# Hybrid attention and expert layer: second half's attention moved ahead of second routing, tables made on the chip, two loads reordered

## What was changed

On TensorE all of the second half's attention and its output projection now come ahead of the second router group's scores and ahead of the first mix; steps of VectorE and ScalarE are moved to match. Two score steps are cut in halves around other work. The `wo` slots are used from the fifth gather on (`FEW` 8 to 4). The identity, the pair-sum matrix, the index row and the distance tables are made on GpSimd instead of loaded; the sliding window's keys are loaded once and doubled on the chip. The sums of squares begin before the third key split. The loads of the norm weights and of the second half of the peer keys stand behind router weights.

```diff
-FEW, LATER = 8, (0, 1, 2, 3, 8, 4, 5, 6, 7)
+FEW, LATER = 4, (0, 1, 2, 3, 8, 4, 5, 6, 7)
...
...
# SyncE: loads
-            load(small[:, :], w["small"], small_in)
...
-            for k in range(KD):
-                load(w_q[:, k, :], w["w_q"][k], q_in[k])
+            for k in range(KD // 2):
+                load(w_q[:, 2 * k:2 * k + 2, :], w["w_q"][k].rearrange("p (a d) -> p a d", a=2), q_in[k])
...
-            load(dist_raw, w["tabs"], tabs_in)
...
-            load(keys[:, :, :, :], w["keys"].rearrange("p (h c n) -> p h c n", h=2 * PAIRS, c=2), keys_in)
+            load(keys[:, 0:PAIRS], w["keys"][0].rearrange("p (h c n) -> p h c n", h=PAIRS, c=2), keys_in)
...
-            load(gains[:, :, :], w["gains"].rearrange("p (a c) -> p a c", a=2), gains_in)
             for i in range(PAIRS):
                 if i == 0:
                     sp.wait_ge(S["q_made"], 1)
                 if i == 2:
+                    load(gains[:, :, :], w["gains"].rearrange("p (a c) -> p a c", a=2), gains_in)
                     sp.wait_ge(S["hid_made"], 1)
                 load(wq[i], w["wq"][i].rearrange("p (k c) -> p k c", k=KD), wq_in[i])
+            load(keys[:, PAIRS:], w["keys"][1].rearrange("p (h c n) -> p h c n", h=PAIRS, c=2), keys_late_in)
...
...
# TensorE
+            scores(4, 0, 2)
             turn_h(0)
-            pe.wait_ge(keys_in, 16)
-            scores(4)
+            scores(4, 1, 2)
             peer_queries(0, 0)
             pe.wait_ge(S["oT_kept"], 2)
             sum_h(0)
             turn_queries(0, 0)
-            scores(5)
+            scores(5, 0, 2)
+            pe.wait_ge(keys_in, 16)
             peer_scores(0, 0)
+            scores(5, 1, 2)
             send_h(0)
             turn(6)
             turn(7)
             weigh(3)
-            peer_queries(0, 1)
+            peer_queries(0, 1, (0,))
             turn(8)
             turn(9)
+            peer_queries(0, 1, (1,))
+            turn(10)
+            turn(11)
+            weigh(4)
+            pe.wait_ge(S["scores_left"], 1)
+            project_out(1, PAIRS)
+            project_out(1, PAIRS + 1)
+            weigh(5)
+            weigh_compressed(1)
+            project_out(1, PAIRS + 2)
+            project_out(1, PAIRS + 3)
+            for b in range(PAIRS):
+                project_out(1, b)
             turn_queries(0, 1)
             peer_scores(0, 1)
-            weigh(4)
             start_mix(0)
-            turn(10)
             for n in range(TILES):
                 mix(n)
-                if n == 0:
-                    turn(11)
-                    weigh(5)
-                    weigh_compressed(1)
-                if n == 1:
-                    pe.wait_ge(S["gated"], 1)
-                    project_out(1, PAIRS)
-                    project_out(1, PAIRS + 1)
-                    project_out(1, PAIRS + 2)
-                if n == 2:
-                    project_out(1, PAIRS + 3)
-                    project_out(1, 0)
-                    project_out(1, 1)
-                if n == 3:
-                    project_out(1, 2)
-                    project_out(1, 3)
...
...
# GpSimd
+            pool.iota(place, [[0, 1]], base=0, channel_multiplier=1, allow_small_or_imprecise_dtypes=True).then_inc(S["places_set"], 1)
+            pool.iota(ident, [[1, P]], base=0, channel_multiplier=0, allow_small_or_imprecise_dtypes=True).then_inc(S["places_set"], 1)
...
+            pool.tensor_scalar(ident, ident, place, None, ALU.is_equal).then_inc(S["ident_set"], 1)
...
+            pool.wait_ge(S["projected"], 5)
+            pool.iota(dist_raw[:, 0:SEQ], [[-1, SEQ]], base=0, channel_multiplier=0,
+                      allow_small_or_imprecise_dtypes=True).then_inc(S["wrapped"], 1)
...
+            pool.tensor_scalar(beyond[:, 0:SEQ], dist_raw[:, 0:SEQ], wrap[:, 0:1], MASKED, ALU.is_gt, ALU.mult).then_inc(S["wrapped"], 1)
...
+            pool.tensor_tensor(dist_raw, dist_raw, beyond, ALU.add).then_inc(S["wrapped"], 1)
...
-            root(S["h_mean"], H_COL[0] + 1, S["h_rstd"])
...
             for n in range(TILES - SPLIT):
+                if n == 1:
+                    root(S["h_mean"], H_COL[0] + 1, S["h_rstd"])
...
...
# VectorE
-            dve.wait_ge(own_in, 16)
-            own_step.add(dve.tensor_scalar(nsink[:, :], sink, -1.0, None, ALU.mult))
...
+            add_squares(1, KD // 2)
             split_low(KS)
...
+            add_squares(KD // 2, KD)
             split_low(KW)
...
             scale(6)
             scale(7)
+            finish_h(0)
+            route_first(0)
             scale(8)
             scale(9)
-            finish_h(0)
-            route_first(0)
             shift(10)
             shift(11)
+            scale(10)
+            scale(11)
             route_second(0)
...
                 dot(n)
-                if n == 0:
-                    scale(10)
```

More of the change, by code:

```diff
@@ L156, in program @@
     cand = part(r4, 2 * D + 512, TOPK * TOPK)
-    small_at, n_small = columns(SMALL)
     own_at, n_own = columns(OWNC)
     tabs_at, n_tabs = columns(TABS)
[L161 to L164, removed]
+    own = sb("own", [P, n_own])
+    ident, pairsum = sb("ident", [P, P])[:, :], sb("pairsum", [P, P])[:, :]
+    place, iota = sb("place", [P, 1])[:, :], sb("iota", [P, TOPK])[:, :]
+    gain2T = own[:, own_at["gain2T"]]
+    pe_sb = own[:, own_at["pe"]].rearrange("p (v l) -> p v l", v=2)
+    row, wrap, nearest, future, window = (own[:, own_at[n]] for n in ("row", "wrap", "nearest", "future", "window"))
     h2 = xo = own[:, own_at["xo"]].rearrange("p (w c) -> p w c", w=WAVES)
-    pairsum, sink = (own[:, own_at[n]] for n in ("pairsum", "sink"))
+    sink = own[:, own_at["sink"]]
     ones = sb("ones", [P, P])[:, :]
     slope_n, slope_s = own[:, own_at["slope_n"]], own[:, own_at["slope_s"]]
-    diag, iota = own[:, own_at["diag"]], own[:, own_at["iota"]]
+    diag = pairsum[:, 0:WT]
     w2 = sb("w2", [P, 2, 2, HD])
@@ L234, in program @@
     k_raw = [part(k_landed, KD, KD, P), part(k_landed, KD + KD * P, KD, P), t_n[:, :, :].rearrange("p s (k c) -> p (s k) c", c=P)]
+    ksw_raw = part(k_landed, KD, KD, HD)
+    ksw_twice = ksw_raw.unsqueeze(2).to_broadcast([P, KD, 2, HD])
+    halved = lambda a: a.rearrange("p k (d c) -> p k d c", d=2)
     slots = [wo[:, 2 * i:2 * i + 2, :].rearrange("p k c -> p (k c)") for i in range(4)]
@@ L311, in load_k @@
             def load_k(n):
-                load(k_raw[RAW_SLOT[n]], w["w_k"][n].rearrange("p (k c) -> p k c", k=KD), k_in[n])
+                if n == KSW:
+                    load(ksw_raw, w["w_ksw"].rearrange("p (k c) -> p k c", k=KD), k_in[n])
+                else:
+                    load(k_raw[RAW_SLOT[n]], w["w_k"][n].rearrange("p (k c) -> p k c", k=KD), k_in[n])
             def load_half(n, a, done):
@@ L423, in scores @@
                     rows = slice(g * HD, (g + 1) * HD)
-                    pe.matmul(scores_ps(g)[:, 0:width], qT[rows, wave, kind // 2, :], kT[rows, 0:width],
-                              start=True, stop=True).then_inc(S["scored"], 1)
+                    mm = pe.matmul(scores_ps(g)[:, cols], qT[rows, wave, kind // 2, :], kT[rows, cols], start=True, stop=True)
+                    if part == parts - 1:
+                        mm.then_inc(S["scored"], 1)
             def turn(n):
@@ L490, in _ @@
             project_k(KSW)
-            pe.wait_ge(small_in, 16)
+            pe.wait_ge(S["ident_set"], 1)
+            pe.wait_ge(S["pairsum_set"], 1)
             pe.wait_ge(S["diagonal"], 1)
@@ L615, in peer_queries @@
                     pe.wait_ge(S["h_spread"], 2)
-                for b in range(2):
+                for b in parts:
                     for c in range(4):
@@ L633, in peer_scores @@
                 pe.wait_ge(S["pqT_kept"], at + 1)
+                if i == 1 and wave == 0:
+                    pe.wait_ge(keys_late_in, 16)
                 for c in range(2):
@@ L739, in split_k @@
                     act.wait_ge(S["projected"], n - 1)
-                act.copy(k_hi[:, n % 2], k_raw[RAW_SLOT[n]]).then_inc(S["k_high"], 1)
+                if n == KSW:
+                    act.copy(halved(k_hi[:, n % 2]), ksw_twice).then_inc(S["k_high"], 1)
+                else:
+                    act.copy(k_hi[:, n % 2], k_raw[RAW_SLOT[n]]).then_inc(S["k_high"], 1)
             def square(k):
@@ L780, in _ @@
                     act.copy(k_hi[:, VC, halves[0]], k_raw[RAW_SLOT[VC]][:, halves[0]]).then_inc(S["vc_high"], 1)
+            for k in range(KD // 2):
+                square(k)
             split_k(KS)
-            for k in range(KD):
+            for k in range(KD // 2, KD):
                 square(k)
@@ L865, in tile @@
                 col = H_COL[n // (TILES // 2)] + 2
-                if n % TOPK == 0:
+                if n and n % TOPK == 0:
                     gate_exponentials(n // TOPK)
@@ L890, in _ @@
             keep_turned(7)
+            act.wait_ge(S["weighed"], 4)
+            keep_out(act, 1, SWA_PS[1], PAIRS)
```

(50 more changed lines are left out.)

58 lines of the change are left out of this document (35 added, 23 removed).

## What the kernel has to compute

```python
a = rms_norm(x, ln1_g)                      # x: 512 tokens x 1024
proj = a @ w_in                             # queries, keys, values, gates
o_n = nsa_attention(...)                    # 8 heads: compressed, selected, window branch
o_s = swa_attention(...)                    # 8 heads, window 128, with sinks
h = x + concat([o_n, o_s]) @ w_out
# peer_ffn(rms_norm(h, ln2_g)), 8 heads, per token:
q = (h @ wq).reshape(B, T, 8, 2, 128)
s = einsum('bthcd,hcnd->bthcn', q, keys)    # 2 x 128 scores a head
s1, i1 = top_k(s[..., 0, :], 16); s2, i2 = top_k(s[..., 1, :], 16)
cs, ci = top_k(all 256 sums s1 + s2, 16)
eidx = take(i1 * 128 + i2, ci); gate = softmax(cs)
act = gelu(einsum('cd,ced->ce', h, u[eidx]))
h = h + einsum('ce,ced->cd', gate * act, v[eidx])
return rms_norm(h, lnf_g)
```

## The kernel as it stood

| What | Value |
|---|---|
| Median of three runs | 318.68 us |
| Profiled execution, its own time | 310.31 us |
| Span of its slowest core | 308.4 us |
| Spans of the eight cores | 305.6 to 308.4 us |
| Mean granted TensorE clock, core 1 | 0.715 |
| Busy: PE, DVE, ACT, POOL | 59%, 60%, 35%, 35% |
| Moved by DMA | 96.92 MB, of them 67.12 MB on the indirect queue |
| Mean rate of DMA | 314 GB/s |

### Its profile

The page is one execution under the profiler, slowest core; times in us unless marked ns, Lnnn a source line. Parts: engine busy times, 40 slices in busy tenths (PEclk is TensorE's granted clock), DMA queues, the critical chain, the costliest instruction groups (busy, mean ns, idle before and its releaser), DMA issues.

```text
span 308.4 us, 4344 instructions; the slowest of 8 cores (305.6 to 308.4 us)
## 1 busy us (share of the span) xinstructions
PE 183.0 (59%) x1528; PEld 94.3 (31%) x1528; DVE 183.6 (60%) x530; ACT 106.5 (35%) x263; POOL 107.1 (35%) x99
## 2 busy tenths in 40 slices
PE   7698999999998782831860465044532433332324
PEld 7586899355544450310320011000100000000001
DVE  2648652538468954678559887985544544545460
ACT  4647243239444541111342233026212125211232
POOL 0020104425035147510341487145655453448000
PEclk9799899999999997685795555555555555555555
DMA  6999999799996999999999999999999999999990
GB/s 162 288 308 343 350 336 313 268 317 324 327 346 167 290 344 317 328 337 341 341 338 351 337 334 338 347 323 330 324 346 341 340 344 345 335 343 341 305 326 33
DMA packets 15461, 96.92 MB, mean 314 GB/s; under 512 B 1728, under 2 KB 2256, under 8 KB 6608
## 3 DMA queue, kind: packets, MB, share of 16 engines
q0 software_dynamic: 9824, 67.12, 64.8%
q1 hardware_dynamic: 5616, 29.53, 29.0%
HBM read 96.38 MB, written 0.26 MB: 313 GB/s over the span
## 4 chain that ended last, share of the span: by engine, by line
PE 32%; DMA 31%; DVE 22%; ACT 6%; issue 5%; POOL 3%; POOLq 1%; SPq 0%; DVEq 0%; ACTq 0%
DMA wo<-in_uv,expert 20%; DMA wo<-in_uv,tail 6%; PE ps L619 4%; PE ps L665 4%; DVE v_rows L1225 3%; DMA v_rows<-in_uv,expert 3%; DVE wo L1225 3%; PE ps L516 2%; DMA r<-in_xT 2%; PE ps L509 2%; PE ps L424 2%; ACT act_out L869 2%; DVE r L1264 2%; POOL v_rows L996 1%; PE ps L382 1%
## 5 line engine op out<-in xcount | busy, mean ns | idle before, releaser
L665 PE MATMUL ps<-v_rows,rstd_b 128*32 128x256 f32 x304 | 37.0, 575 | 60.6 <-ACT rstd_b L874 54.9
L996 POOL DMA_INDIRECT v_rows<-in_uv,expert x36 | 44.8, 1244 | 57.9 <-PE ps L665 44.2
L1225 DVE CUSTOM_DVE_ANT_0 v_rows<-v_rows,r 128x1024 f32<-128x1024 f32 x38 | 46.5, 1223 | 23.8 <-DMA v_rows<-in_uv,expert 23.5
L869 ACT ACTIVATE act_out<-act_in,stat 128x1 f32<-128x1 f32 x64 | 18.9, 295 | 114.0 <-DVE act_in L1225 113.9
L665 PE MATMUL ps<-wo,rstd_b 128*32 128x256 f32 x208 | 26.8, 606 | 49.9 <-ACT rstd_b L874 49.6
L996 POOL DMA_INDIRECT wo<-in_uv,expert x24 | 29.7, 1236 | 37.8 <-PE ps L665 34.9
L1225 DVE CUSTOM_DVE_ANT_0 wo<-wo,r 128x1024 f32<-128x1024 f32 x26 | 31.8, 1223 | 15.5 <-DMA wo<-in_uv,expert 14.5
L665 PEld LDWEIGHTS ps<-v_rows,rstd_b 128*32 128x32 f32 x304 | 7.6, 132 | 87.3 <-ACT rstd_b L874 85.6
L1237 DVE SCALAR_TENSOR_TENSOR wgt<-act_out,rgsum,gate 128x1 f32<-128x1 f32 x64 | 14.1, 220 | 29.8 <-ACT act_out L869 29.7
L874 ACT ACTIVATE rstd_b<-own,wgt 128x32 f32<-128x32 f32 x64 | 20.6, 321 | 21.1 <-DVE wgt L1237 21.1
L665 PEld LDWEIGHTS ps<-wo,rstd_b 128*32 128x32 f32 x208 | 5.2, 136 | 71.0 <-ACT rstd_b L874 67.6
(11 more groups left out here) (202 smaller groups left out, 366.4 us busy)
## 6 DMA issues: line engine op xcount, KB each, us to landing
r<-in_wq SPq DMA_DIRECT2D x4, 2048.0 KB, 21.0
r<-in_w_q SPq DMA_DIRECT2D x8, 512.0 KB, 18.3
r<-in_w SPq DMA_DIRECT2D x2, 2048.0 KB, 15.0
wo<-in_w_out SPq DMA_DIRECT2D x1, 4096.0 KB, 17.2
r<-in_xT SPq DMA_DIRECT2D x8, 256.0 KB, 7.8
r<-in_w_v SPq DMA_DIRECT2D x1, 1376.0 KB, 14.0
k_raw<-in_w_k SPq DMA_DIRECT2D x2, 512.0 KB, 13.1
keys<-in_keys SPq DMA_DIRECT2D x1, 1024.0 KB, 14.2
```

What stands on the lines that cost most here:

```text
L665: mm = pe.matmul(ps[c * WT:(c + 1) * WT, MIX_BANK[wave], 0:QUARTER], spread[:, n % 4, :], v_part(n)[:, c * QUARTER:(c + 1) * QUARTER], sta ...
L869: act.activation(act_out[:, n:n + 1], act_in[:, n:n + 1], ACT.Gelu_apprx_tanh, scale=stat[:, col:col + 1]).then_inc(S["geluded"], 1)
L996: pool.indirect_dma_start(rows, None, table, bass.IndirectOffsetOnAxis(ap=at, axis=0)).then_inc(got, 16)
L1225: dve.tensor_tensor_reduce(u_part(n), u_part(n), h_reps[n // (TILES // 2)], 1.0, 0.0, ALU.mult, ALU.add, act_in[:, n:n + 1]).then_inc(S["d ...
```

## A guess before measuring

It took TensorE's work up to the first routing, then the transfer of expert rows, as the bounds. 1.5 + 1.0 + 0.3 - 0.5 = 2.3 us less on about 311 us gave 308.7 us, range 305 to 315 us.

## Timing with the edit

The edit saved 0.54% of the run time.

| | Before | After |
|---|---|---|
| Median of nine runs | 318.68 us | 310.15 us |
| Ratio of undisturbed runs, 95% interval | | 0.9946 [0.9923, 0.9970] |
| Profiled execution, its own time | 310.31 us | 310.15 us |
| Spans of the eight cores | 305.6 to 308.4 us | 301.8 to 308.3 us |
| Mean of the eight spans | 307.0 us | 304.7 us |

The two medians mix undisturbed runs with runs in which one die had a lower clock (before from 311.36 to 321.57 us, after from 309.77 to 326.15 us), so the ratio is the result: 0.5% faster, about 1.7 us of 311. The unedited changed kernel was timed again on two chips beside later experiments, with ratios of 0.9967 [0.9927, 1.0007] and 1.0041 [1.0012, 1.0071].

The account below looks back on a forecast made before the run.

Parts of the forecast that it names:

- four terms: Gains of 1.5, 1.0 and 0.3 us less a charge of 0.5 us, summed to 2.3 us less on about 311 us.
- The wait for the sums of squares: Ahead of the first gather, TensorE stands still in 25 to 30 us behind the last additions of squares; starting them earlier saves 1.5 us.
- The two score steps: On the chain to the first expert index, half of each 1.06 us step moves into an existing wait: about 1.0 us less.
- The dropped bytes: Dropped tables and doubled keys, about 0.7 MB before the gathers, weren't the limit: at most a few tenths, 0.3 us summed.
- The hole: Transfer gap before the fifth gather, which waits for the second half's projection: up to 1.5 us possible, 0.5 us charged.
- The strongest way to the other side: Second half's attention delays its projection and fifth gather until about 113 us; engines dry some 5 us, kernel ends at 313 us.

## Looking back

### Why the prediction was right in its direction and wrong in its terms

The main cause: the expert gathers start 3.2 us earlier in the mean of the cores (91.2 us instead of 94.4), and the moved attention gives a part of that back. The fifth gather now waits for the second half's output projection, 14.4 to 17.4 us after the first gather (12.6 to 12.8 us before the change), while the four before it keep the DMA engines busy for only about 12.5 us. On the slowest core the DMA engines were idle for 3.8 us in 105 to 115 us, and its gathers took 216.4 us from first issue to the end, where before every core took 211.9 to 213.2. So the mean core gained 2.3 us (307.0 to 304.7), the slowest one in the profile only 0.1 us (308.4 to 308.3), and the timed ratio was 0.9946, or 1.7 us. The start was earned by TensorE's shorter wait for the sums of squares: with these sums alone put back in their old place, the first gathers left 2.8 us later than those of a kernel beside it that differs otherwise only in the fifth gather's slot. The give-back was shown by runs on one chip: with the old order of the attention put back the ratio to the kernel before fell from 1.0041 to 0.9989 (these two intervals touch), and with only the fifth gather's slot changed to one that is free sooner it fell to 0.9978 (these are apart). Both had streams of 212.6 to 212.8 us in the mean instead of 214.3. On a second chip, profiles with and without the late fifth gather had streams of 216.8 to 217.6 us alike, so there the give-back isn't seen.

**What bounds the kernel.** The prediction said that the rows' transfer bounds it and that only the start and the holes can move. This held. The rate of the long stretch stayed at 336 GB/s, and each core's end followed its gathers.

**The time and the base.** It forecast 2.3 us less on 311 and gave 308.7 us; the run had 1.7 us less and 310.15 us. That is within the range, but against the median of 318.68 us that stood in front of the reader 308.7 us promises 3%, which the change doesn't have. A forecast should have said that its base was 311 us and why. That 2.3 us came near 1.7 us is luck, and so is that it equals the fall of the mean span: none of its four terms was borne out at its size, and their errors cancel.

**The wait for the sums of squares, priced at 1.5 us: too low.** The wait was on the path. With the sums put back alone, the first gathers left 2.8 us later (94.7 instead of 91.9 us). On five cores TensorE's granted clock fell to 0.66 in the 5 us behind the wait, in which it was busy all the time, and they left at 95.3 us in the mean; on three it stayed at 1.00, and they left at 93.7. In the kernel before all eight cores had the fall, which takes 1.7 us: with the wait that is 3.2 us, as much as the first gathers gained. The Trainium skill, "TensorE: Matmul & The Clock Gate", "HAM oscillation — how this bites in real kernels", describes a kernel in which each wait of TensorE for a transfer, of about 3 to 5 us, is followed by work at the lower clock, a penalty besides the wait itself. This case agrees that there is such a penalty, 1.7 us here, but shows it behind a wait of only 1.5 us, and on some cores not at all.

**The two score steps, priced at 1.0 us: not seen.** No run put them back. But the wait and its clock alone make up the 3.2 us that the first gathers gained, so an estimate leaves a few tenths for the score steps at most.

**The dropped bytes, priced at a few tenths: wrong.** The step was that the engines were idle for 2.8 us just before the gathers, so that bytes couldn't be the limit. But the earlier start uses up that idle time: the first gathers are then in flight beside the last router weights, for which TensorE waits ahead of the projection. With 668 KB of unused loads added the ratio was 1.0046, where a kernel that differs from the changed one by a sooner fifth gather had 0.9899 beside it. That is 1.5%; 0.6% of it is the sooner gather, going by the 0.9978 and 1.0041 above, and what is left, about 0.9% or 2.7 us, is an estimate of what the bytes are worth. That they pay because the start moved is argued, not shown: no run added bytes to the kernel before. With them added, on one core TensorE waited 5.40 us for the weights.

**The hole, priced at 0.5 us with the fifth gather at 107 to 109 us: right in kind, too small in size.** The fifth gather left at 104.5 to 109.3 us, but the first four leave earlier than the sum assumed (91 instead of 95 us) and run out earlier. The stream grew from 212.6 to 213.5 us in the mean of the cores, by 0.9 us, and to 216.4 us on the core that now sets the time, by about 4 where the sum had 0.5; on another chip the sooner fifth gather was worth 0.6%, about 2 us. The strongest way to the other side, engines dry for 5 us, came close on the slowest core (3.8 us). On one other chip the kernel did end slower, at 1.0041, though there its holes were smaller.

**The step that failed most: one core stood for all.** The sum was made on the core that was slowest before, and there it was even too low: it ended 6.1 us earlier, at 302.3 us. The time is that of the slowest core, and the change spread the cores from 2.8 to 6.5 us. Two things in the rows go with the spread; neither was tested alone. One is TensorE's clock early on: the first gather left at 90.1 to 90.9 us on the four cores that kept 1.00 up to 20 us, and at 92.9 us on the one that read 0.50 in 10 to 15 us; core 1, slowest before, read 0.69 there before and 1.00 after. The other is the wait for the last router weights ahead of the second group's router queries: nothing to 1.22 us, and behind the longest wait the clock fell to 0.66 and the 32 matmuls took 3.62 us instead of 1.93. Moving these queries behind the projection didn't mend it: the fifth gather still left 13.8 to 15.3 us after the first, as the attention's own chain is nearly 14 us long, and the second routing came too late instead.

**Left open.** Why the changed kernel is 0.4% slower than before on one chip. There its first gathers left at 95.0 us, not 91.2, and the clock would account for that: in 20 to 30 us it read 0.81 or 0.82 on all cores, and over 20 to 70 us the rows lack 4.6 us of full clock in the mean of the cores (an estimate), where in the first profile of the changed kernel they lack none. What the kernel before lost to this, no trace shows, since none was taken on that chip. What the early start is worth differs as much: with the old order of the attention the kernel was 1.0% faster than before on one chip and 0.1% on the other.

### What to carry to other kernels

When a stream of gathers bounds a kernel, measure from the first issue to the end on every core, before and after: a constant says that only the start counts, a spread says that something runs dry. Work that frees the buffers of the next gather must be done before those in flight have landed. A wait for another load ahead of it in program order delays it, but look at the rest of its chain before moving the wait: here the move won 0.4 us and made other work late. Idle transfer time just ahead of a stream is no proof that bytes are free, since an earlier start uses it up; and a wait of TensorE is to be priced with the matmuls behind it. A core that is slowest in one profile needn't be so in the next.

### What the runs showed of the hardware

- A wait of TensorE of 1.5 us in a stretch otherwise full can be enough for a fall of its clock. Where it fell within one 5 us row, the row reads 0.66, a mix of TensorE's levels of 2.4 and 1.2 GHz, and 1.7 us are lost. It fell on all eight cores of the kernel before, and on five of eight with the sums of squares put back; the other three waited as long and kept 1.00. On the slowest core of the kernel before, the eight matmuls of 512 columns behind the wait took 3.50 us; in the changed kernel the same eight took 2.07 us.
- The granted clock differed between chips under the same load. On the first chip it was 1.00 from 20 to 90 us in the changed kernel; on the chip where this kernel's ratio was 1.0041 it was 0.81 or 0.82 on all cores in 20 to 30 us and 0.81 on cores 4 to 7 in 50 to 60 us, with TensorE busy without a break on both. The Trainium skill, "TensorE: Matmul & The Clock Gate", "Seeing it yourself", tells of a current limit that takes a whole die to 13/16, or 0.81, once three of its cores run dense matmuls; one chip agrees with it, the first one, with all eight cores as busy, doesn't. On the second chip, with the old order of the attention, 0.81 stood on cores 0, 1, 4 and 5 alone in 100 to 115 us, while cores 3 and 6 of the same dies read 1.00.
- In the changed kernel's first profile, the time from the fifth gather to the end was 198.7 to 199.5 us on cores 0, 2, 4 and 6 and 196.5 to 197.6 us on cores 1, 3, 5 and 7. Before, it was 199.4 to 200.6 us on all eight. In a second profile of the changed kernel the even cores again had 198.7 to 200.2 and the odd ones 197.1 to 199.0 us; on the chip with 1.0041 there was no such order (197.8 to 200.2 and 197.5 to 202.6). The Trainium skill, "HBM Reference", "Specifications (TRN2)", has two cores share the bandwidth of one domain; that a core gets more while its partner's engines are dry fits it, but no run here tests it.
